# The first projection's halves in the other order, with the gate beside the second, scattered expert outputs and negated scores

## What was changed

It loads and multiplies the v half first. The norm of v, the multiply by it (now on GpSimd, on v itself instead of on the spatial weights), the spatial products, the gating (VectorE alone, in PSUM) and the splits of the gated rows are issued inside the loop over the u half's 24 chunks. The expert outputs are scattered by an indirect DMA to `pairs_dram`, one row for each token and choice, with empty slots left out by the bounds check; five plain loads, issued behind the first four prefetch loads of the next stage, then fetch both rows of each token. On GpSimd the gather for expert k + 6 is issued behind the scatter of expert k. The index table of the experts has twice the columns. In attention the scores are negated, so that the minimum is the bias and the separate negation goes.

```diff
@@ SyncE @@
+            for k in range(RING, GC):
+                uv_load(k)
...
@@ TensorE @@
-            for part in range(2):
-                with pe.Fori(0, 2) as i:
...
-            pe.wait_ge(gate_vn_v, 2)
-            pe.wait_ge(gate_vn_a, 2)
-            for j in range(GC):
-                if j >= 4:
-                    pe.wait_ge(gate_tmp, j - 3)
+            def spatial(j):
+                pe.wait_ge(gate_vn, j + 1)
+                if j >= 4:
+                    pe.wait_ge(gate_uv, j - 3)
                 for t in range(NT):
-                    ins = pe.matmul(ps[:, j % 4, t * P:(t + 1) * P], v[:, t, j * P:(j + 1) * P],
-                                    ws[:, t, j * P // GCOLS, :], start=True, stop=True)
+                    ins = pe.matmul(ps[:, 4 + j % 4, t * P:(t + 1) * P], v[:, j, t * P:(t + 1) * P],
+                                    wT[:, j * P // GCOLS, :], start=True, stop=True)
                 ins.then_inc(gate_sp, 1)
+
+            for c in range(GC):
+                pe.wait_ge(uv_gelu, GC + c)
+                product(GC + c, c % 2, low_parts(UV0 + (GC + c) // 2, c % 2), of(hh), of(hT_parts))
+                if c == 0:
+                    pe.wait_ge(gate_v8, 1)
+                    pe.matmul(ps[:, 5, 0:GC * NB], ones, v8sq, start=True, stop=True).then_inc(gate_vt, 1)
+                if c >= 2:
+                    spatial(c - 2)
+            spatial(GC - 2)
+            spatial(GC - 1)
...
@@ GpSimd @@
             for j in range(GC):
-                if j % 3 == 2:
-                    continue
-                g.wait_ge(gate_tmp, j + 1)
-                g.tensor_tensor(u[:, j, 0:SEQ], gtmp[:, j % 4, :], u[:, j, 0:SEQ], ALU.mult)\
-                    .then_inc(gate_u, 1)
+                vj = v[:, j, :].rearrange("p (t f) -> p t f", t=NT)
+                g.tensor_tensor(vj, vj, gss[:, 2, 0:NT].unsqueeze(2).broadcast_to([P, NT, P]), ALU.mult)\
+                    .then_inc(gate_vn, 1)
...
@@ VectorE @@
+            def gate(j):
...
+                e.wait_ge(gate_sp, j + 1)
+                e.wait_ge(uv_gelu, GC + j + 2)
+                e.tensor_tensor(u[:, j, SEQ:T], v8g[:, j * NB:(j + 1) * NB], u[:, j, SEQ:T], ALU.mult)
+                to = ps[:, 4 + j % 4, :]
+                link(e, e.scalar_tensor_tensor(to.rearrange("p (t f) -> p t f", t=NT),
+                                               to.rearrange("p (t f) -> p t f", t=NT), sgain[:, j:j + 1],
+                                               bsg[:, j * P // GCOLS, :].unsqueeze(1).broadcast_to([P, NT, P]),
+                                               ALU.mult, ALU.add))
+                e.tensor_tensor(u[:, j, 0:SEQ], to, u[:, j, 0:SEQ], ALU.mult).then_inc(gate_uv, 1)
...
+            for c in range(GC):
+                n = GC + c + 1
+                low(n, UV0 + n // 2, n % 2)
+                if c == 0:
+                    v_norm()
+                if c == 1:
+                    v8_gate()
+                if c >= 3:
+                    gate(c - 3)
+                if c >= 5:
+                    gated_low(c - 5)
...
@@ GpSimd @@
+                def scatter(k):
+                    g.wait_ge(moe_ya, before + k + 1)
+                    g.wait_ge(moe_yv, before + k + 1)
+                    g.indirect_dma_start(
+                        pairs_dram, bass.IndirectOffsetOnAxis(ap=idx_i[0:SLOTS, NE + k:NE + k + 1], axis=0),
+                        ye[0:SLOTS, k % 2, :], None,
+                        bounds_check=TOPK * T - 1, oob_is_err=False).then_inc((moe_st0, moe_st1)[k % 2], 16)
...
-                for t in range(5):
-                    for j in range(TOPK):
-                        g.indirect_dma_start(
-                            yg[0:rows_of(t), t, j, :], None, slots_dram, bass.IndirectOffsetOnAxis(
-                                ap=slot_i[0:rows_of(t), 2 * t + j:2 * t + j + 1], axis=0))\
-                            .then_inc(gathered[t], 16)
@@ SyncE @@
+                for t in range(5):
+                    sp.dma_start(yg[0:rows_of(t), t], pairs_dram.rearrange("(j t) d -> t j d", j=TOPK)[
+                        t * P:t * P + rows_of(t)]).then_inc(gathered[t], 16)
...
@@ TensorE @@
-                    ins = pe.matmul(ps[:, 7, 0:NE], at_slot[:, j, t, :], of_slot[:, j, t, :],
+                    ins = pe.matmul(ps[:, 7, 0:2 * NE], at_slot[:, j, t, :],
+                                    of_slot[:, j, t].rearrange("p w k -> p (w k)"),
...
@@ VectorE @@
-                                                     HD ** -0.5, -3e38, ALU.add, ALU.max, mx[:, k % 2, mp:mp + 1])
-                    link(e, ins)
-                    e.tensor_scalar(nm[:, k % 2, :], mx[:, k % 2, :], -1.0, None, ALU.mult).then_inc(att_neg, 1)
+                                                     -HD ** -0.5, 3e38, ALU.add, ALU.min, nm[:, k % 2, mp:mp + 1])
+                    ins.then_inc(att_neg, 1)
```

More of the change, by code:

```diff
@@ L80 @@
                   ("lt", NE * NE), ("even", 1), ("odd", 1), ("valid", 1), ("iota", NEG),
-                  ("iota99", NEG), ("first", NE), ("eid", NE), ("tile", OVF), ("slot", SLOTS), ("token", 5), ("own", 4)]:
+                  ("iota99", NEG), ("first", NE), ("eid", NE), ("tile", OVF), ("slot", SLOTS), ("token", 5), ("own", 4), ("place", 5 * TOPK)]:
     CONSTS[_name] = (_at, _at + _n)
@@ L264, in build @@
         sqs = take(xflat, DC * T, (NT, P))
-        gtmp = take(xflat, D, (4, SEQ))
-        bsg = take(xflat, DG + 2 * SEQ, (NG, P))
+        v8sq, v8n, v8g = (xflat[:, DC * T + k * GC * NB:DC * T + (k + 1) * GC * NB] for k in range(3))
+        bsg = take(vtmp[:, :, :].rearrange("p a t -> p (a t)"), 0, (NG, P))
         u = take(U, 0, (GC, T))
@@ L296, in build @@
         daT_all = U[:, s0 + 64:s0 + 352]
-        v = take(V, 0, (NT, DG))
+        v = take(V, 0, (GC, SEQ))
         yg = take(V, 0, (5, TOPK, D))
@@ L307, in build @@
         v1 = v0 + 3 * D + PAGES * P
-        mx = take(V, v1, (2, 2))
         nm = take(V, v1 + 4, (2, 2))
@@ L334, in build @@
         slot_f = sb("slot_f", [P, 5, TOPK])
-        slot_i = sb("slot_i", [P, 5 * TOPK], I32)
         pair_w = sb("pair_w", [P, 5, TOPK])
         ovf_i = sb("ovf_i", [1, 1 + OVF], I32)
-        zeros = V[:, 4 * D:5 * D]
         idx_f = sb("idx_f", [P, 2 * TOPK * 5])
-        idx_i = sb("idx_i", [P, NE], I32)
+        idx_i = sb("idx_i", [P, 2 * NE], I32)
+        ov_place = sb("ov_place", [P, 1], I32)
         at_slot = take(V, 8 * D, (TOPK, 5, SLOTS))
-        of_slot = take(V, 8 * D + 10 * SLOTS, (TOPK, 5, NE))
+        of_slot = take(V, 8 * D + 10 * SLOTS, (TOPK, 5, 2 * NE)).rearrange("p j t (w k) -> p j t w k", w=2)
         ov_rel = take(vtmp[:, :, :].rearrange("p a t -> p (a t)"), 4 * SLOTS, (TOPK, 5))
@@ L350, in build @@
         gfin = hTflat[:, 0:D]
-        vtflat = vtmp[:, :, :].rearrange("p a t -> p (a t)")
-        v8sq, v8n, v8g = (vtflat[:, k * GC * NB:(k + 1) * GC * NB] for k in range(3))
-        ws = take(hTflat, 0, (NT, NG, P))
         VS = hTflat[0:NB, 0:DG]
@@ L401, in build @@
             "uv", "gelu tp ev sq")
-        (gate_var, gate_root, gate_rs, gate_vn_v, gate_vn_a, gate_vs, gate_sp, gate_tmp, gate_u,
-         gate_uv, gate_su, gate_vt, gate_v8) = sems(
-            "gate", "var root rs vn_v vn_a vs sp tmp u uv su vt v8")
+        (gate_var, gate_root, gate_rs, gate_vn, gate_vs, gate_sp, gate_uv, gate_vt, gate_v8, gate_out) = sems(
+            "gate", "var root rs vn vs sp uv vt v8 out")
         (back_cp, back_tp, back_add) = sems(
@@ L489, in _, with uv_load @@
             w_uv = a["w_uv"][0].rearrange("(p c) n -> p c n", c=DC)
+            def uv_load(k):
+                col = DG + k * 256 if k < GC // 2 else (k - GC // 2) * 256
+                load(UV0 + k, w_uv[:, :, col:col + 256], (DC, 256))
             for k in range(RING):
@@ L566, in experts @@
                 load(base + 46, wd[14], (2, D))
-                store_rows(0, 12)
                 load(base + 47, wd[15], (2, D))
-                store_rows(0, 13)
                 behind(0, 4)
[L571 to L574, removed]
+                for st in (moe_st0, moe_st1):
+                    sp.wait_ge(st, 16 * (before + NE) // 2)
+                sp.wait_ge(moe_over, layer + 1)
+                for t in range(5):
+                    sp.dma_start(yg[0:rows_of(t), t], pairs_dram.rearrange("(j t) d -> t j d", j=TOPK)[
+                        t * P:t * P + rows_of(t)]).then_inc(gathered[t], 16)
+                behind(4, 6)
             experts(MOE0, 0, lambda lo, hi: [kvq_load(KVQ0 + k) for k in range(lo, hi)])
@@ L615, in _ @@
         def _(g):
[L616 to L623, removed]
+            g.wait_ge(uv_ev, GC + 1)
             g.dma_start(bsg.rearrange("p g t -> p (g t)"),
@@ L637, in _ @@
                 g.dma_start(x[0:rows_of(t), t, :], src).then_inc(again_x, 16)
+            g.wait_ge(gate_v8, 2)
+            g.dma_start(out["gmlp_v_sample"][0, :, 0, :], VS).then_inc(gate_out, 16)
             def moe_rows(layer):
```

(249 more changed lines are left out.)

82 lines of the change are left out of this document (22 added, 60 removed).

## The program it belongs to

```python
def gmlp_mixer(h, w_uv, sgu_gain, w_s, b_s, w_o):      # w_uv: 1024 x 6144, u half and v half of 3072
    z = jax.nn.gelu(h @ w_uv)
    u, v = jnp.split(z, 2, axis=-1)
    v = rms_norm(v, sgu_gain)
    return (u * chunk_spatial_gate(v, w_s, b_s)) @ w_o, v   # 128x128 causal mixing in 8 groups, + b_s

def hierarchical_moe(...):       # 16 experts of width 256, two of them for each token
    hid = silu(hf @ w_gate[e]) * (hf @ w_up[e])
    y = sum over the token's two experts of weight * (hid @ w_down[e])

def diff_attention(...):         # 8 heads, two score maps each
    p = softmax(s + bias); a = p[:, 0] - lam * p[:, 1]
```

## The kernel as it stood

| | us |
|---|---|
| time, median of 3 runs (1436.25 to 1440.21) | 1437.87 |
| the profiled execution's own time | 1445.11 |
| its span | 1443.2 |
| TensorE matmul busy | 1180.5 (82%) |
| VectorE busy | 768.7 (53%) |
| ScalarE busy | 593.9 (41%) |
| GpSimd busy | 185.9 (13%) |
| DMA, mean over the span | 173 GB/s |

### Profiler output for the unedited kernel

How to read it: one execution, slowest core, us unless ns; L and a number is a source line. 1 busy time by engine, 2 the same in 40 slices (tenths; PEclk the granted TensorE clock), 3 DMA queues, 4 the chain that set the end, 5 groups by cost and what they waited for, 6 DMA issues and landing times. The chain is left out here.

```text
span 1443.2 us, 20587 instructions
## 1 busy us (share of the span) xinstructions
PE 1180.5 (82%) x7743; PEld 1020.5 (71%) x7743; DVE 768.7 (53%) x1255; ACT 593.9 (41%) x1147; POOL 185.9 (13%) x127
## 2 busy tenths in 40 slices
PE   1799999997799976799990698894797976799990
PEld 1799999997699976566650698883444876666650
DVE  2322223336922234677763447886976434677765
ACT  4423234443422233455532644431676343455542
POOL 0100000002300000211102004545200001111102
PEclk9899999999899985899995799997698885899995
DMA  8422322222122221599995026656257121599965
GB/s 252 175 94 94 103 89 85 74 77 72 62 89 88 88 87 61 191 382 374 377 341 200 10 96 203 213 210 242 89 191 277 46 78 56 216 379 368 357 241 202
DMA packets 109855, 250.01 MB, mean 173 GB/s; under 512 B 12646, under 2 KB 71294, under 8 KB 101582
## 3 DMA queue, kind: packets, MB, share of 16 engines
q1 hardware_dynamic: 89344, 218.25, 41.8%
q0 software_dynamic: 9296, 24.75, 4.8%
q10 hardware_dynamic: 11142, 6.03, 1.5%
HBM read 225.50 MB, written 31.75 MB: 178 GB/s over the span
## 5 line engine op out<-in xcount | busy, mean ns | idle before, releaser
L1053 PE MATMUL ps<-hT_parts,wh 128*128 128x260 f32 x1280 | 368.0, 288 | 0.0
L1053 PEld LDWEIGHTS ps<-hT_parts,wh 128*128 128x128 f32 x1280 | 248.1, 194 | 0.0
L1446 DVE TENSOR_TENSOR ring_parts<-ring,wh 128x1024 fp32r<-128x1024 f32 x80 | 97.9, 1225 | 248.2 <-ACT wh L733 248.2
L1051 PE MATMUL ps<-x_parts,wh 128*128 128x260 f32 x768 | 219.8, 286 | 7.8 <-ACTq L772 7.0
L1052 PE MATMUL ps<-x_parts,ring_parts 128*128 128x260 f32 x768 | 217.6, 283 | 0.0
L1051 PE MATMUL ps<-V_parts,wh 128*128 128x260 f32 x512 | 148.0, 289 | 7.4 <-DVE U_parts L1562 4.4
L1051 PEld LDWEIGHTS ps<-x_parts,wh 128*128 128x128 f32 x768 | 145.7, 190 | 8.3 <-ACTq L772 7.2
L1052 PE MATMUL ps<-V_parts,ring_parts 128*128 128x260 f32 x512 | 146.7, 286 | 0.0
L1052 PEld LDWEIGHTS ps<-x_parts,ring_parts 128*128 128x128 f32 x768 | 145.5, 190 | 0.0
L1051 PE MATMUL ps<-U_parts,wh 128*128 128x260 f32 x384 | 115.2, 300 | 22.5 <-DVE ring_parts L1449 22.5
L850 ACT ACTIVATE V_parts<-ring 128x2048 fp32r<-128x2048 f32 x64 | 121.0, 1913 | 23.6 <-DMA ring<-in_w_e_up 17.6
(11 more groups left out here) (274 smaller groups left out, 2197.3 us busy)
## 6 DMA issues: line engine op xcount, KB each, us to landing
ring<-in_w_e_gate SPq DMA_DIRECT2D x32, 1024.0 KB, 7.5
ring<-in_w_e_up SPq DMA_DIRECT2D x32, 1024.0 KB, 10.3
ring<-in_w_e_down SPq DMA_DIRECT2D x32, 1024.0 KB, 8.2
ring<-in_w_uv SPq DMA_DIRECT2D x24, 1024.0 KB, 5.5
slots_dram<-U SPq DMA_DIRECT2D x32, 512.0 KB, 5.5
ring<-in_cache_k SPq DMA_DIRECT2D x32, 512.0 KB, 4.4
ring<-in_cache_v SPq DMA_DIRECT2D x32, 512.0 KB, 5.2
ring<-in_w_gmlp_o SPq DMA_DIRECT2D x12, 1024.0 KB, 4.9
```

The costliest lines, as they stand in the source:

```text
L1051: pe.matmul(to, wh[:, chunk % 2, c, :], x_h, start=first and c == 0, stop=False)
L1053: ins = pe.matmul(to, wh[:, chunk % 2, c, :], rhs_l(c, half), start=False, stop=last and c == DC - 1)
L1446: e.tensor_tensor(low_parts(b, half), w, plain(wh[:, chunk % 2]), ALU.subtract).then_inc(split_lo, 1)
```

## A guess before measuring

Between the projections it took the norm, gating and splits, not TensorE, as the limit. Sum: 1437.9 less 20 (first projection), 4 (plain loads), 4 (halved stores) and 2 (negation) gives 1408 us, range 1394 to 1422.

## On the chip

The kernel now needs 2.5% less time.

The changed kernel takes 1402.96 us (median of 4 runs, 1396.12 to 1405.38), against 1437.06 for the kernel before on the same chip: a ratio of 0.9751, 95% interval 0.9713 to 0.9790, or 34 to 36 us less. The profiled executions took 1404.25 us after (span 1402.4) and 1445.11 before, whose own time stood 8 us above its median, so single stages are compared with that in mind.

The account below looks back on a forecast made before the run.

Parts of the forecast that it names:

- The gate fits beside the second half's chunks: First projection: gate and split add some 2.5 us per chunk beside about 5.7 us of TensorE, so they fit.
- The feared chain over four engines: Second half's chunks: product, gate, split, next weights stall 2 us per chunk, costing 48, ending near 1456 us; slower: chance 0.05.
- 45 us shrink to the 25 of the spatial products, which gives 20: Between first and back projection: TensorE keeps only its 24.8 us of spatial products, giving back 20 us.
- What is left after the last chunk lies behind the first back products: End of the first projection: work still exposed after the last chunk is covered by the first back products; no separate size.
- Plain loads instead of ten gathers: 2 us per layer: After the last expert: five plain loads replace ten indirect gathers, moving the same 4.3 MB; 2 us per layer, 4 in all.
- Halved stores: 4 us: Expert outputs: scattering only real rows halves the 16.8 MB of stores, giving 4 us.
- the forecast's own remark that these stages are mostly TensorE's: Expert stages: mostly TensorE's, said beside the 4 us given to halved stores; no size of its own.
- The negation is 0.14 us, half hidden: 2 us: Attention: the negation dropped from 32 steps is about 0.14 us each on VectorE, half hidden, giving 2 us.
- The doubled index table: about 1 us per layer: Index table of the experts: doubling adds about 1 us per layer, left inside the uncertainty and out of the sum.

## Review

### Why the prediction was right, and where its steps were wrong

The forecast was 1408 us, from 20 us in the first projection, 4 for the fetch of expert rows, 4 for smaller stores and 2 for the negation. It measured 1402.96. The main cause is the first and was named rightly: **TensorE stood idle or short of work between the two projections, and the norm, the gating and the splits now run on other engines while TensorE multiplies.** With that part alone the kernel takes 18 us less (ratio 0.9859), about half of the whole, and TensorE's idle time from 46 us to the end of the back projection falls from 19.8 to 8.9 us. The other large part, 14 us with the scattered outputs alone, was forecast at 8, half of it from a term that gave nothing. That the sum came within 5 us is partly luck: the 4 us for smaller stores did not come, and they stood in for part of a wait that the sum had not counted.

- *The gate fits beside the second half's chunks.* It does: from 215 to 357 us TensorE is busy 142.00 of 142 us. A chunk takes 6.63 us instead of 5.74, the 0.9 us of spatial products. The feared chain over four engines (2 us of stall in each chunk) did not come.
- *45 us shrink to the 25 of the spatial products, which gives 20.* The subtraction left out work. In these 45 us TensorE was busy for 30.88, not 25: 24 transposes of the sample's gate values (4.3 us) and the start of the back projection lie there too, and they remain. So 14 us were idle. That 18 came all the same is also the clock: up to the end of the back projection idle time fell by 11 us with this part alone, and the same 3810 matmul records took 5.2 us less (459.94 us instead of 465.17); in the 45 us the mean granted clock had been 0.87.
- *What is left after the last chunk lies behind the first back products.* This step failed. The back projection starts 22.5 us earlier (359.36 us instead of 381.86), but it ends only 17.3 earlier. The sample's transposes now stand between its products. And the reload of the residual rows, which now waits for these transposes, held a weight split and so TensorE for 4.6 us, and the granted clock fell to 0.50, the lower of its two levels, behind that. With VectorE's wait moved to the first addition, hole and low clock were gone and the kernel took 5.8 us less by medians.
- *Plain loads instead of ten gathers: 2 us per layer.* Near: from the first fetch's issue to the first combination of expert rows it is 5.2 us instead of 6.7 in the first layer, 6.0 instead of 7.5 in the second. What the sum put at nothing is the wait ahead of the fetch, for the last expert's store: 4.1 us instead of 14.6 in the first layer. There that store had stood behind the prefetch of the next stage in SyncE's queue. Exchanging the order of stores and prefetch alone gave 6 to 8 us. The Trainium skill, page "DMA: Bandwidth & Descriptors", section "Queues, rings and completion order", says that each DMA engine takes the descriptors of one ring in order. The trace agrees: 15 us from copy to landing behind the loads, 4.3 us with none ahead in the second layer.
- *Halved stores: 4 us.* Wrong, nothing shows: with the scatter alone the expert stages take 178.1 and 177.7 us, with whole stores and another order 177.7 and 177.8. TensorE was busy for 165.63 of 175 us there (580 to 755 us in the kernel before), which fits the forecast's own remark that these stages are mostly TensorE's.
- *The negation is 0.14 us, half hidden: 2 us.* Mis-sized. In attention it took 478 ns on average, and 1.30 to 2.66 us in the six steps in which GpSimd was multiplying. Taken out alone it gave 3.5 us (ratio 0.9971). Not all of its time went: the wait for GpSimd moved to the next small operation, the product with lambda, which takes 503 ns on average instead of 220. But that one stands behind the exponential, and ScalarE's wait for VectorE ahead of the exponentials fell from 22.9 to 10.6 us. Why TensorE gained only 3 us of these 12 is not shown.
- *The doubled index table: about 1 us per layer.* Not seen: from the clearing of the row buffers to the first gather 20.45 us in the first layer, against 20.63 before.

### What to carry to other kernels

Price a stretch by what the bounding engine must still do in it, and then look for the buffers whose reuse the new order delays: the reload of the residual rows was the only wait that the overlap left TensorE. Count all that the engine does in the stretch: it was busy for 31 of the 45 us, not 25. For a DMA that ends a chain, read what its queue issued just ahead of it; by the two timelines, waits in the issuing queue had moved large prefetches right in front of the last store. Take an operation's duration from the stage in which it runs, and when you remove it, look for the operation that inherits its wait. Where two traces hold the same number of matmul records, compare busy and idle time apart: in attention 4.8 of the 5.3 us were the same 1911 records at a higher granted clock, 0.85 instead of 0.83.

### What the runs showed of the hardware that was not expected

A tiny operation of VectorE can take as long as a GpSimd multiply. The group of the negation in the kernel before, first while GpSimd has multiplies to do (870 to 1030 us), then in the stretch behind them (1030 to 1190 us); the numbers are busy us, mean ns and idle us before:

```profile
L1865 DVE TENSOR_SCALAR V<-V 128x2 f32<-128x2 f32 x7 | 11.1, 1579 | 0.2
```

```profile
L1865 DVE TENSOR_SCALAR V<-V 128x2 f32<-128x2 f32 x25 | 4.2, 169 | 0.9
```

Six of the seven run beside a multiply and take 1.30 to 2.66 us; the first falls between two and takes 0.17. Two of the six in VectorE's timeline (start us, us), and GpSimd's multiplies at the same time:

```profile
1009.00 1.53 DVE L1865 TENSOR_SCALAR V<-V 128x2 f32<-128x2 f32 x1
...
1017.60 2.06 DVE L1865 TENSOR_SCALAR V<-V 128x2 f32<-128x2 f32 x1
```

```profile
1008.16 2.35 POOL L679 TENSOR_TENSOR V<-ring,hT 128x1024 f32<-128x1024 f32 x1 [2.02 <-DVE V L1812]
...
1017.29 2.34 POOL L679 TENSOR_TENSOR V<-ring,hT 128x1024 f32<-128x1024 f32 x1 [2.28 <-DVE V L1812]
```

Each negation ends with the multiply, at 1010.5 and 1019.6 us, however little it has to do. The Trainium skill, page "SBUF — State Buffer", section "Who interferes with whom", says that GpSimd shares a port pair with VectorE, that operations of this kind can use it, and that the second to start is blocked until the first is done. The traces agree: 1.30 to 2.66 us beside a multiply, 0.17 in the stretch behind them.

Taking the operation out does not take the wait out. In the kernel after, the next small operation waits in its place (840 to 1000 us), and a reciprocal of the same size as the negation does not:

```profile
L1901 DVE SCALAR_TENSOR_TENSOR V<-V,neglam 128x1 f32<-128x1 f32 x7 | 10.6, 1517 | 0.2
...
L1900 DVE RECIPROCAL V<-V 128x2 f32<-128x2 f32 x7 | 1.1, 159 | 0.0
```

In the first projection of the kernel after, the gate's product of 128x8 elements takes 999 ns while GpSimd multiplies v and 159 ns afterwards, but the operations that read PSUM keep their 0.75 and 0.69 us beside GpSimd. That held up nothing here: TensorE is busy throughout that stretch (142.00 of 142 us).
